# The first block taken one 128-row tile at a time, with tile 1 of it placed among the row gathers, and every second V row of layer 0, tile 0 added by VectorE

## What was changed

The first block becomes a generator `first(t)` for one tile. `first(0)` runs at the start, among the loads of w_ada; `first(1)` is put, with `hybrid(1)`, among the gathers of layer 0, tile 0. So w_in, w_out, w_up and w_down are loaded twice, once for each tile. In the feed-forward, h is now the stationary operand and w_up the moving one (512 columns), and the result is transposed; two edge columns of tile 0's gate are kept for tile 1's convolution. The modulation's shift and scale are applied as per-partition columns after the transpose, no longer as rows. Until tile 1 of the first block is done, the gather ring has 9 places, the other 5 hold the first block's buffers. The fixed pace numbers give way to sums of the steps' own costs. In layer 0, tile 0, VectorE adds every second V row and not every fourth.

```diff
+NH = 9
-PACE = (296.0, 216.3, 243.3)
-def by_vector(j):
-    return j % 4 == 3
+def by_vector(l, t, hd, j):
+    return j % 2 == 1 if (l, t) == (0, 0) else j % 4 == 3
...
+    def first(t):
+        put("norm", f"x{t}")
+        yield 3.0
+        put("hT", f"x{t}")
+        yield 3.0
+        yield from projection(("win", t), (t,))
+        put("pm", t)
...
+        yield from attention(("a1", t), 4, 6.0 + 3.0 * t)
...
+        yield from projection(("wo", t), (t,))
...
+        for ch in range(12):
+            if ch < 11:
+                put("upm", ch, t)
+            if ch:
+                put("up", ch - 1, t)
+            yield 8.0
+        put("fold", 1)
+        yield from projection(("dn", t), (t,))
...
-    together(16 + 32 * 7, PACE[0], c00, hybrid(1), choose(1, 0))
+    together(16 + 32 * 7, dense[n + 1:] + pieces(first(1), hybrid(1), choose(1, 0)))
...
+            def upm(ch, t):
+                b, ps = take(("upm", ch, t), "act")
...
+                    for k in range(4):
+                        ins = pe.e.matmul(ps, hTB[:, 4 * g + k, :], slot[sl][:, k, :], start=(g == 0 and k == 0),
+                                          stop=(g == 1 and k == 3))
...
+            def up(ch, t):
+                ready(("upm", ch, t))
+                b, ps = take(("up", ch, t), "vec")
+                for i in range(4):
+                    ins = pe.e.transpose(ps[:, 128 * i:128 * i + 128], upb[ch % 2][:, 128 * i:128 * i + 128], ident)
+                ins.then_inc(full[b], 1)
...
+        free, done_first, ring = deque(range(NH)), False, {}
+        for s in steps:
+            if s == ("add", "g1"):
+                free.extendleft(reversed(range(NH, NG)))
```

More of the change, by code:

```diff
@@ L4 @@
 from concourse import mybir
+from collections import deque
 from contextlib import ExitStack
@@ L58, in ada @@
             yield
+            if i not in (0, 4):
+                put("total", i - 1)
             put("ada", i, 1)
[L60 to L68, removed]
+            if i not in (0, 4):
                 put("finish", i - 1)
+            if i == 3:
+                put("total", 3)
+                put("finish", 3)
             yield
+        put("total", 11)
+        put("finish", 11)
+        yield
     def projection(name, tiles):
@@ L90, in attention @@
             yield cost
+    def first(t):
[5 more added lines that the diff above has]
+        put("pm", t)
+        yield 4.0
+        put("aqk", t)
+        yield 4.0
+        put("py", t)
+        yield 3.0
+        yield from attention(("a1", t), 4, 6.0 + 3.0 * t)
+        put("fold", 0)
+        put("cat", t)
+        yield 2.0
+        yield from projection(("wo", t), (t,))
+        put("norm", f"y{t}")
+        yield 3.0
+        put("add", f"y{t}")
+        yield 3.0
+        put("norm", f"f{t}")
+        yield 3.0
+        put("hT", f"f{t}")
+        yield 3.0
+        for ch in range(12):
[6 more added lines that the diff above has]
+        yield from projection(("dn", t), (t,))
+        put("norm", f"g{t}")
+        yield 3.0
+        put("add", f"g{t}")
+        yield 3.0
@@ L92, in order @@
     put("start")
+    mods = ada()
+    next(mods)
     put("columns")
-    mods = ada()
     for _ in range(6):
         next(mods)
[L97 to L104, removed]
-    put("angles")
[L106 to L139, removed]
+    now = first(0)
+    next(now)
+    next(mods)
+    put("angles")
+    for n, _ in enumerate(now):
+        if n % 2 or n > 11:
+            next(mods, None)
+        if n == 27:
+            put("late")
     def hybrid(t):
-        if t:
-            put("norm", "h1")
+        put("norm", f"h{t}")
         yield 3.0
@@ L214, in upto, with pieces, together @@
             at[0] += 1
-    def together(until, total, *slow):
-        first, spent = at[0], 0.0
-        for gen in slow:
+    def pieces(*gens):
+        n, found = len(steps), []
+        for gen in gens:
             for units in gen:
-                spent += units or 1.0
-                upto(min(until, first + int((until - first) * spent / total)))
-        upto(until)
[L224 to L229, removed]
-        pass
-    c00 = choose(0, 0)
-    while ("pick", 0, 0, 0, 6) not in steps:
-        next(c00)
-    together(16 + 32 * 7, PACE[0], c00, hybrid(1), choose(1, 0))
+                found.append((steps[n:], units or 1.0))
+                del steps[n:]
+            found.append((steps[n:], 0.0))
+            del steps[n:]
+        return found
+    def together(until, dense):
+        first, spent, total = at[0], 0.0, sum(units for _, units in dense)
+        for part, units in dense:
+            steps.extend(part)
+            spent += units
+            upto(min(until, first + int((until - first) * spent / total)))
+        upto(until)
+    for _ in hybrid(0):
+        pass
+    dense = pieces(choose(0, 0))
+    n = next(n for n, (part, _) in enumerate(dense) if ("pick", 0, 0, 0, 6) in part)
+    for part, _ in dense[:n + 1]:
+        steps.extend(part)
+    together(16 + 32 * 7, dense[n + 1:] + pieces(first(1), hybrid(1), choose(1, 0)))
     upto(16 + 32 * 8)
-    together(16 + 32 * 15, PACE[1], mla(0), choose(0, 1))
+    together(16 + 32 * 15, pieces(mla(0), choose(0, 1)))
     upto(16 + 32 * 16)
-    together(16 + 32 * 23, PACE[2], mla(1), choose(1, 1))
+    together(16 + 32 * 23, pieces(mla(1), choose(1, 1)))
     upto(16 + 32 * 24)
@@ L327, in program @@
         row = [gring[:, D * i:D * (i + 1)] for i in range(NG)]
[L329 to L334, removed]
+        accs = [gring[:, 512 * i:512 * i + 512] for i in range(2)]
+        post = [gring[:, D * i:D * (i + 1)] for i in (1, 2)]
+        cw = gring[:, 3 * D:3 * D + 128]
+        cw2 = gring[:, 3 * D + 128:3 * D + 256]
@@ L335, in program @@
+        crow = gring[0:8, 3 * D + 256:3 * D + 384]
+        ones = gring[:, 3 * D + 384:3 * D + 512]
         cT8 = small[:, 0:8]
         cact = small[:, 12:20]
[L337 to L342, removed]
@@ new lines, in program @@
+        vproj = [keep[:, 4480:5248], proj[:, 1792:2560]]
+        cat = [h[t][:, 0:512] for t in range(2)]
+        mixT = [h[t][0:64, 512:1024] for t in range(2)]
+        gT = fb[:, 0:2816].rearrange("p (j s) -> p j s", j=22)
+        conv = [fb[:, 2816 + 256 * i:3072 + 256 * i] for i in range(4)]
+        ybuf = fb[:, 3840:4864]
+        upb = [ybuf[:, 512 * i:512 * i + 512] for i in range(2)]
+        gbuf = [keep[:, 5248 + 260 * i:5508 + 260 * i].rearrange("p (j s) -> p j s", j=2) for i in range(3)]
@@ L376, in counted @@
             return {s: n for n, s in enumerate((s for s in steps if s[0] in kinds), 1)}
-        norm_n = {s[1]: n for s, n in counted(("xnorm", "norm")).items() if s[0] == "norm"}
-        h_n = {s[1]: n for n, s in enumerate((s for s in steps if s[0] == "mod" or (
-            s[0] == "norm" and (s[1][0] in "hcm" or s[1][:3] == "fin"))), 1)}
+        norm_n = {s[1]: n for s, n in counted(("norm",)).items()}
+        h_n = {s[1]: n for n, s in enumerate(
+            (s for s in steps if s[0] == "norm" and s[1][0] not in "yg"), 1)}
         x_n = {s[1]: n for s, n in counted(("add",)).items()}
@@ L384, in program @@
         chosen_n = {key: n // 7 for key, n in chosen_n.items()}
[L385 to L386 removed]
         dot_n = {s[1:]: n for s, n in counted(("u",)).items()}
[L388 to L389 removed]
+        sum_n = {s[1:]: n for n, s in enumerate((s for s in steps if s[0] == "v" and not by_vector(*s[1:])), 1)}
+        add_n = {s[1:]: n for n, s in enumerate((s for s in steps if s[0] == "v" and by_vector(*s[1:])), 1)}
         round_n = {r: n for n, r in enumerate(ROUNDS, 1)}
@@ L398, in program @@
                 roped_n[s] = len(roped_n) + 1
+        free, done_first, ring = deque(range(NH)), False, {}
+        for s in steps:
+            if s == ("add", "g1"):
+                free.extendleft(reversed(range(NH, NG)))
+                done_first = True
+            elif s[0] in "uv" and len(s) == 5:
+                i = free.popleft()
+                free.append(i)
+                past = [g for g in ring if ring[g][0] == i]
+                ring[s] = (i, 16 * (len(past) + 1), past[-1] if past else None)
         loads = []
@@ L408, in program @@
                 loads.append((s, 1))
[L409 to L414, removed]
+            elif s[0] == "pm":
+                loads.append((s, 4 + s[1]))
+            elif s[0] == "upm":
+                loads += [((*s, g), 2) for g in range(2)]
         w_at, w_before, tally = {}, {}, [0] * NW
@@ L423, in program @@
         w_free = {s: (ada_read, 2 * s[1] + s[2] + 1) for s, _ in loads if s[0] == "ada"}
+        w_free.update({("pm", t): (pool_read, t + 1) for t in range(2)})
         def norm_small(name):
[L426 to L429, removed]
+            at = 32 + 16 * (norm_n[name] % 8)
+            return [small[:, at + i:at + i + 1] for i in range(8)]
         def unit_small(name, u):
@@ L514, in columns @@
             def columns():
-                pe.wait_ge(l_cols, 80)
```

(168 more changed lines are left out.)

422 lines of the change are left out of this document (154 added, 268 removed).

## The computation

```python
mod = silu(c) @ w_ada + b_ada                       # w_ada 1024 x 6144
sh_m, sc_m, gt_m, sh_f, sc_f, gt_f = split(mod, 6)
h = rms_norm(x, g_pre_mix) * (1 + sc_m) + sh_m
x = x + gt_m * rms_norm(mixing(h, w_in, w_out), g_post_mix)    # w_in 1024 x 2560, w_out 512 x 1024
h = rms_norm(x, g_pre_ffn) * (1 + sc_f) + sh_f
up = h @ w_up                                       # w_up 1024 x 5632, halves: gate, val
gate = causal_conv3(gate, conv_w) + conv_b          # row s needs rows s-1 and s-2
y = (gelu(gate) * val) @ w_down                     # w_down 2816 x 1024
x = x + gt_f * rms_norm(y, g_post_ffn)
```

```python
x = x + sum_e gelu(h . U[e]) * gate[e] * V[e]       # 128 experts for each row of x
```

## The kernel as it stood

| | before |
|---|---|
| median of 3 runs | 2203.3 us |
| the profiled execution: its own time, and the span of its trace | 2205.29 us, 2203.5 us |
| PE busy | 1670.1 us (76%) |
| DVE busy | 1352.7 us (61%) |
| ACT busy | 379.4 us (17%) |
| POOL busy | 1146.8 us (52%) |
| DMA packets | 720.81 MB, mean 327 GB/s |
| of these, gathers (q0) | 536.94 MB, 63.5% of the 16 engines' span |
| granted TensorE clock, mean | 0.891 of full speed |

### Profiler output for the unedited kernel

How to read it: one execution, slowest core, us unless ns; L and a number is a source line. 1 busy time by engine, 2 the same in 40 slices (tenths; PEclk the granted TensorE clock), 3 DMA queues, 4 the chain that set the end, 5 groups by cost and what they waited for, 6 DMA issues and landing times.

```text
span 2203.5 us, 15894 instructions
## 1 busy us (share of the span) xinstructions
PE 1670.1 (76%) x4674; PEld 848.0 (38%) x4674; DVE 1352.7 (61%) x3250; ACT 379.4 (17%) x913; POOL 1146.8 (52%) x1028
## 2 busy tenths in 40 slices
PE   3997999988467778885886787659778875676666
PEld 1465886445223333432333333224443332222222
DVE  6554431133798565698555669965565897666554
ACT  1022000013012122211122222111222211111111
POOL 0000000000476466675765777776578677777775
PEclk9978999996788989997887999889999997888998
DMA  9851654292799989997999999999999999999998
GB/s 347 292 181 58 206 180 167 67 320 83 269 375 345 399 324 317 402 405 262 379 402 380 355 401 406 404 350 402 395 399 372 406 370 322 394 408 409 402 409 319
DMA packets 254484, 720.81 MB, mean 327 GB/s; under 512 B 24518, under 2 KB 49598, under 8 KB 253886
## 3 DMA queue, kind: packets, MB, share of 16 engines
q0 software_dynamic: 147456, 536.94, 63.5%
q1 hardware_dynamic: 106942, 182.85, 23.3%
HBM read 718.66 MB, written 1.05 MB: 327 GB/s over the span
## 4 chain that ended last, share of the span: by engine, by line
PE 46%; DVE 19%; POOL 14%; DMA 10%; issue 7%; ACT 3%; SPq 1%; DVEq 0%; ACTq 0%; POOLq 0%
PE PS L567 14%; POOL gring L1582 14%; PE PS L749 8%; PE PS L750 7%; PE PS L679 7%; DMA gring<-in_peer_v_dram,sel_idx 7%; DVE gring L1427 6%; PE PS L506 3%; PE PS L652 2%; DVE xs L1446 2%; PE PS L616 2%; DMA wring<-in_hyb_w_in_dram 2%; DMA gring<-in_peer_u_dram,sel_idx 1%; PE PS L633 1%; DVE work L1235 1%
## 5 line engine op out<-in xcount | busy, mean ns | idle before, releaser
L1582 POOL DMA_INDIRECT gring<-in_peer_u_dram,sel_idx x512 | 587.7, 1148 | 781.7 <-DVE sel_g L1420 574.4
L749 PE MATMUL PS<-gring,diags 128*128 128x512 f32 x768 | 470.9, 699 | 413.2 <-ACT diags L981 258.3
L1427 DVE CUSTOM_DVE_ANT_0 gring<-gring,hs 128x1024 f32<-128x1024 f32 x512 | 615.9, 1220 | 207.7 <-DMA gring<-in_peer_u_dram,sel_idx 206.5
L1582 POOL DMA_INDIRECT gring<-in_peer_v_dram,sel_idx x512 | 558.9, 1092 | 257.4 <-issue 146.4
L750 PE MATMUL PS<-gring,diags 128*128 128x512 f32 x768 | 443.4, 662 | 0.0
L567 PE MATMUL PS<-wring,hTs 128*128 128x512 f32 (+3 forms) x968 | 412.0, 575 | 15.2 <-DMA wring<-in_hyb_w_in_dram 8.4
L749 PEld LDWEIGHTS PS<-gring,diags 128*128 128x128 f32 x768 | 147.8, 215 | 638.6 <-issue 329.3
L567 PEld LDWEIGHTS PS<-wring,hTs 128*128 128x128 f32 x968 | 181.0, 196 | 227.6 <-issue 223.8
L750 PEld LDWEIGHTS PS<-gring,diags 128*128 128x128 f32 x768 | 165.1, 215 | 221.2 <-issue 221.2
L981 ACT ACTIVATE diags<-consts,acts 128x128 f32<-128x128 f32 x384 | 136.7, 394 | 354.6 <-PE PS L750 315.3
L1446 DVE SCALAR_TENSOR_TENSOR xs<-gring,acts,xs 128x1024 f32<-128x1024 f32 x128 | 164.3, 1284 | 28.5 <-DMA gring<-in_peer_v_dram,sel_idx 22.5
(11 more groups left out here) (181 smaller groups left out, 1119.2 us busy)
## 6 DMA issues: line engine op xcount, KB each, us to landing
wring<-in_peer_w_q_dram SPq DMA_DIRECT2D x32, 1024.0 KB, 14.0
wring<-in_w_ada_dram SPq DMA_DIRECT2D x24, 1024.0 KB, 9.8
wring<-in_w_up_dram SPq DMA_DIRECT2D x44, 512.0 KB, 5.2
wring<-in_hyb_w_in_dram SPq DMA_DIRECT2D x20, 1024.0 KB, 10.3
wring<-in_w_in_dram SPq DMA_DIRECT2D x10, 1024.0 KB, 8.5
wring<-in_w_down_dram SPq DMA_DIRECT2D x10, 1024.0 KB, 5.0
wring<-in_hyb_w_out_dram SPq DMA_DIRECT2D x8, 1024.0 KB, 21.2
gring<-in_peer_u_dram,sel_idx POOLq DMA_INDIRECT x512, 7.1
```

What stands on the lines that cost most here:

```text
L749: pe.e.matmul(ybank[0], d, row[i % NG][:, 0:512], start=first, stop=last)
L1427: e.tensor_tensor_reduce(row[i % NG], row[i % NG], h[t], 1.0, 0.0, ALU.mult, ALU.add, acts[:, c:c + 1]).then_inc(dotted, 1)
L1582: gp.e.indirect_dma_start(out=row[i % NG], out_offset=None, in_=table, in_offset=bass.IndirectOffsetOnAxis(ap=sel_idx[:, c:c + 1], axis=0) ...
```

## Timing with the edit

Change in run time: +5.2%.

The changed kernel takes 2321.8 us (median of 10 runs) against 2206.0 us before: a ratio of 1.052, 95% interval 1.050 to 1.054, 5.2% slower. The profiled execution spans 2330.1 us, some 10 us more than the median, so differences between traces come out about that much larger than differences between medians.

What follows compares the result with a forecast made beforehand. TensorE's chain of waits was taken to bound the time until the first gather at 575 us, mostly bytes the stretch after it; 2203 - 185 + 120 = 2138 us, range 2080 to 2200.

Steps and rivals of the forecast that it cites:

- What comes back: Stretch after the first gather, bound by bytes: tile 1 loads 47 MB of weights again, 116 to 126 us at 373 to 405 GB/s.
- 185 us earlier: Front of the kernel: with tile 1 of the first block gone, the first gather moves from 575 to near 390 us.
- 160 to 66, 76 to 25, 35 saved, 8 lost: Front, us: feed-forward's first product 160 to 66, second 76 to 25; attention and projections save 35; an unoverlapped norm costs 8.
- The V rows: Gather stage: VectorE gets 32 more V rows, 41 us at 1.28 us each, has room; TensorE loses about as much.
- The rival that came nearest: Among gathers: first(1)'s chains hold every engine's list, 9 places cover the wait; some 215 us, total 2233; slower by over 1%: 0.08.

## Afterwards

### Why the prediction was wrong

The forecast was 2138 us, and the kernel took 2321.8 us, slower by 5.2%. Its steps, held against the runs:

**"What comes back": the step that failed.** The forecast priced the return of tile 1 among the gathers by bytes, 47 MB at 373 to 405 GB/s, about 120 us, because DMA was full after the first gather (share 0.94 over the first gather stage, 1.0 later). The stage grew by 274 us. With tile 1's weight loads cut to a quarter, 35 MB less, the kernel took 2327 us, no less than before the cut: in this stage the bytes were a floor that lay well below. At the 385 GB/s that the kernel before moves in its next stage, the 220 MB of the longer stage (290 GB/s for 760 us) would take an estimated 573 us. What the forecast put at nothing is tile 1's own time on the engines' ordered lists, TensorE's above all. TensorE is busy for 522 us in the stage, and for 312 us when tile 1 stands in front of the gathers instead; with tile 1 among them it also waits, by 93 us more than in the kernel before. In tile 1's feed-forward a round of 14.2 us is product, wait for the diagonal behind the convolution on ScalarE's list, V row, and again. Halving tile 1's products took 46 us off, having VectorE add nearly all V rows 61 us, both with every byte still loaded; a gather ring of six places in place of nine cost only 16 us.

**"185 us earlier": right in kind, sizes were off.** The first gather came 155 us earlier. The forecast's own terms (160 to 66, 76 to 25, 35 saved, 8 lost) add up to 172 us and not to 185. The feed-forward's first product was taken as bound by the loads of w_up, 66 us for a tile (23 MB at the 370 GB/s named are 62); it was bound by TensorE, 11 times 7.3 us and a start, some 84 us with no wait for a load, and w_down took 39.8 us and not 25. Of this kind of product a time for half the rows could have been had from the rows before: half of 160 and half of 76. The Trainium skill says, in FP8 and Floating Point Precision, section TensorE Precision Notes, that a true FP32 matmul makes four passes through the array; that agrees with the 0.86 us per matmul of 512 columns that this trace shows (6.87 us for eight, at a granted clock of 0.98 from 165 to 237 us; 4 times 512 columns, counted as one for each clock at 2.4 GHz, are an estimate of 0.85 us).

**The V rows: taken as neutral, and a gain.** The forecast put 41 us more on VectorE against as much less on TensorE. But in the stage before, a V row cost TensorE about 2.8 us of busy time (with idle time in front of it besides) against 1.28 us on VectorE. With every fourth V row on VectorE again and all else as changed, the kernel took 2363 us, 41 us more. It was the good half of the change; the first half by itself stands at 157 us above the kernel before.

**The rival that came nearest.** The forecast named the chains holding every list, with first(1) at its full length of 215 us, and 2233 us. That is the side on which the time ended, but still too small: alone in front tile 1 takes 236 us, and among the gathers 271 us (2203 - 155 + 271 = 2319 us). Its condition, that only 9 gather places cover the wait, carries little of it as far as the run with six places shows.

The main cause, with its numbers: taking the first block tile by tile makes it 79 us longer, and placing the second among the gathers hides none of it. With tile 1 moved in front of the gathers, everything else as changed, the kernel took 2286 us: 82 us above the kernel before it, because the first block ends at 519 us instead of 440. Of these 79 us 24 are more busy time of TensorE, at a granted clock of 0.88 in place of 0.94, and 55 are more waiting: 26 of them for norms and convolutions, gaps that the other tile seems to have filled before. The other 36 us, to 2322 us, are what the place among the gathers costs over the place in front (271 us against 236). The Trainium skill, in Perfetto Trace Analysis, section Optimization Strategy, says that performance may be improved by interleaving regimes in which different engines are the most contended. Here the interleaving lost 36 us: TensorE was already busy for 70% of the gather stage in the kernel before, and each engine goes through one list.

The 93 us of added waiting in the stage (274 us less 181 us of TensorE's busy time) can be placed: 55 us more stand in front of transposes, 26 us of which wait for norms, 26 us more in front of the diagonals (37.6 us of all their waits lie in the feed-forward of tile 1), and 12 us more behind loads of the hybrid attention's first weight (15.9 us against 4.1). Left open is how much of it another order of these steps would win back; none was tried.

### What to carry to other kernels

A full DMA share warns of a floor under the time, and does not say what an added piece costs: before work is moved under a stage, add its time to each engine's list in that stage, and compare the longest of them with the stage, not only its bytes with the bandwidth. Work that is moved in as a chain (norm, transpose, product, convolution) should be priced at its length alone: on ordered lists it held up the rest here by that length and more (236 us alone, 271 us among the gathers). Splitting a batch in two to start something earlier can give up the overlap between its halves (79 us here); time the split alone first, at the old place.

### What the runs showed of the hardware

Cutting 35 MB of loads out of a stage that showed a DMA share of 0.83 changed its length by nothing (760.5 and 760.8 us); the share fell to 0.72. So a share over 0.8 left room here. And the granted clock was lower where TensorE's work came in pieces: 0.94 over the first 440 us of the kernel before (busy 88%), 0.88 over the first 519 us with the two tiles one after the other (busy 79%), 0.73 in the stage in which VectorE added nearly all V rows (busy 57%). In two rounds of tile 1's feed-forward (685 to 711 us) the granted clock was 0.56 and 0.50 of full speed, near the lower of its two levels (1.2 and 2.4 GHz), in the 3.3 to 3.5 us of the V row, each right behind 3.5 us in which TensorE had stood idle, and 1.00 and 0.87 in the products that followed. The same matmul by which a V row is added (its first half) took 709 ns a record in the first gather stage before, at a granted 0.86, and 862 ns in that of the changed kernel, at 0.81.
